# Unit 0's opening reordered on three engines, and the score mask moved from VectorE to TensorE

### Which function is being tuned?

```python
for l in range(DEPTH):                                  # DEPTH = 2, SEQ = 256, D_MODEL = 1024
    h = rms_norm(x, norm_mix[l])
    cols = h @ w_in[l]
    y_a = diff_attention(...)                           # 4 heads, CHUNK = 64, Q_BLOCK = 128
    y_b = s5_mixer(...)                                 # complex diagonal scan, gelu, GLU, norm
    y_c = rwkv7_mixer(...)                              # delta-rule state
    x = x + concatenate([y_a, y_b, y_c]) @ w_out[l]
    x = x + peer_ffn(rms_norm(x, norm_ffn[l]), ...)     # per token 8 heads x 16 expert rows of u and v

# diff_attention
s = jnp.where(k_chunk[None, :] <= q_chunk[:, None], s, -jnp.inf)
p = jax.nn.softmax(s, axis=-1)
a = p[:, :, 0] - lam_full * p[:, :, 1]
o = rms_norm(a @ v, subln) * (1.0 - lam_init)
# s5_mixer:    y = Re(x C) + d_skip * u ; yg = gelu(y) ; out = yg * sigmoid(yg @ w_glu + b_glu)
# rwkv7_mixer: y = layernorm(y) * ln_w + ln_b + sum(r * k * r_k) * v
```

### Which lines change?

On DVE in unit 0, the second half of the S5 scan comes ahead of the copies of RWKV's right side, `inverted("o")` comes ahead of the S5 skip term, and the bonus products (`r * k * r_k`) come behind `attended()` instead of within `products()`. On PE in unit 0, `right_side()` comes ahead of the level-5 product and `o_length()` ahead of `s5_output()`. ACT's scaled copy in `o_roots` becomes a function of its own, called at the same place. In every unit the -1e30 that masks a quarter or an eighth of the scores is no longer filled in by DVE; a second matmul with one contraction row (`head_ones[0:1, :]`, one on the first 64 columns, times -1e30) adds it in PSUM.

```diff
@@ DVE, every unit: score_max
-                        ins = V.memset(banks[m][0:CHUNK, :, kv - CHUNK:kv], -1e30)
-                    own.add(ins)
-                    dve.wait_ge(s_dve, own.count)
-                    for m in range(2):
@@ PE, every unit: score_pair
-                            last = mm(score_banks(n, (hp,), m)[:, j, :], qT[ms_, 2 * hp + j, :], kT[ms_, 2 * hp + j, 0:kv], start=True, stop=True)
+                            dst = score_banks(n, (hp,), m)[:, j, :]
+                            mm(dst, qT[ms_, 2 * hp + j, :], kT[ms_, 2 * hp + j, 0:kv], start=True, stop=False)
+                            last = mm(dst[:, kv - CHUNK:kv], head_ones[0:1, :], eps[0:1, 2:3].broadcast_to([1, CHUNK]), start=False, stop=True)
@@ DVE: products
-                    tt(rw["rp"][:, :, :], rr, rw["ep"][:, :, :], ALU.mult)
-                    own(tt(rw["k2"][:, :, :], rw["k2"][:, :, :], rr, ALU.mult))
-                    for b in range(2):
-                        ins = ts(rw["rk"][:, b, :], rw["k2"][:, b, :], col("rw_r_k", layer, b), None, ALU.mult)
-                    own.add(ins)
+                    own.add(tt(rw["rp"][:, :, :], rr, rw["ep"][:, :, :], ALU.mult))
+                    if n:
+                        bonus_products()
@@ DVE: first
                     combined(1)
+                    s5_scan(1)
                     right_side()
-                    s5_scan(1)
                     s5_back_re()
                     carried()
                     s5_back_im()
                     outputs_begun()
+                    inverted("o")
                     s5_skip()
-                    inverted("o")
                     attended()
+                    bonus_products()
                     outputs()
@@ PE: first
                     level_update(4)
+                    right_side()
                     level_product(5)
-                    right_side()
                     level_update(5)
...
                     solve_lower()
-                    pe.wait_ge(z_ok, 2)
+                    o_length()
                     s5_output()
-                    o_length()
                     spread("o")
                     outputs()
```

More of the change, by code:

```diff
@@ L267, in build_program @@
         small = sb("small", [P, 64])
-        eps = sb("eps", [P, 2])
+        eps = sb("eps", [P, 3])
         cum = sb("cum", [P, 2, P + 1])
@@ L633, in _ @@
             own.add(nc.gpsimd.memset(eps[:, 1:2], RW_EPS))
+            own.add(nc.gpsimd.memset(eps[:, 2:3], -1e30))
             own.add(nc.gpsimd.iota(ti[:], pattern=[[1, P]], base=0, channel_multiplier=0))
@@ L862, in o_squares, with o_scaled, o_roots @@
                     act.wait_ge(o_sq_ok, n + 1)
-                def o_roots():
+                def o_scaled():
                     own.add(A_(normed[:, n % 2, 512:1024], bank[3][:, :], ACT.Copy, scale=subln[:, layer:layer + 1]))
                     act.wait_ge(s_act, own.count)
+                def o_roots():
                     act.wait_ge(oss_ps, n + 1)
@@ L1005, in first @@
                     solved(1)
+                    o_scaled()
                     o_roots()
@@ L1445, in decay, with bonus_products @@
                     dve.wait_ge(cum_ok, n + 1)
+                def bonus_products():
+                    own(tt(rw["k2"][:, :, :], rw["k2"][:, :, :], rr, ALU.mult))
+                    for b in range(2):
+                        ins = ts(rw["rk"][:, b, :], rw["k2"][:, b, :], col("rw_r_k", layer, b), None, ALU.mult)
+                    own.add(ins)
                 def products():
```

### What does the profiler show before the change?

The page is one execution under the profiler, slowest core; times in us unless marked ns, Lnnn a source line. Parts: engine busy times, 40 slices in busy tenths (PEclk is TensorE's granted clock), DMA queues, the critical chain, the costliest instruction groups (busy, mean ns, idle before and its releaser), DMA issues. The chain is left out here.

```text
span 1763.1 us, 18075 instructions
## 1 busy us (share of the span) xinstructions
PE 1359.1 (77%) x5530; PEld 780.4 (44%) x5530; DVE 1340.3 (76%) x3353; ACT 405.2 (23%) x984; POOL 1127.9 (64%) x1043
## 2 busy tenths in 40 slices
PE   7987789687889389877997779878878747656657
PEld 6766544344366155445574444444446312222212
DVE  8949799883787879976758899977578686677553
ACT  5422123233111213323220222323021211001000
POOL 1005666776766857776666676767577666667664
PEclk9988899897989689988998889989889869987889
DMA  9469999999999999998999999999999999999998
GB/s 280 142 209 360 347 405 404 353 336 334 373 407 399 380 361 372 408 377 278 396 405 409 404 405 405 405 348 344 361 389 409 398 372 351 374 387 368 370 364 324
DMA packets 202147, 639.62 MB, mean 363 GB/s; under 512 B 22666, under 2 KB 39940, under 8 KB 202052
## 3 DMA queue, kind: packets, MB, share of 16 engines
q0 software_dynamic: 147728, 537.72, 79.6%
q1 hardware_dynamic: 49628, 99.92, 15.5%
q10 hardware_dynamic: 4696, 0.83, 0.2%
HBM read 637.35 MB, written 1.05 MB: 362 GB/s over the span
## 5 line engine op out<-in xcount | busy, mean ns | idle before, releaser
L669 POOL DMA_INDIRECT arena<-in_peer_u_dram,expert x512 | 564.7, 1103 | 335.8 <-issue 144.1
L669 POOL DMA_INDIRECT arena<-in_peer_v_dram,expert x512 | 555.4, 1085 | 270.9 <-issue 144.6
L2726 PE MATMUL bank<-arena,diag 128*128 128x512 f32 x768 | 448.2, 668 | 223.3 <-DMA arena<-in_peer_v_dram,expert 120.5
L2011 DVE SCALAR_TENSOR_TENSOR arena<-arena,normed 128x1024 f32<-128x1024 f32 x364 | 434.5, 1224 | 60.5 <-DMA arena<-in_peer_u_dram,expert 40.9
L2729 PE MATMUL bank<-arena,diag 128*128 128x512 f32 x768 | 430.4, 644 | 0.5 <-issue 0.5
L2726 PEld LDWEIGHTS bank<-arena,diag 128*128 128x128 f32 x768 | 143.6, 208 | 421.6 <-issue 386.5
L2729 PEld LDWEIGHTS bank<-arena,diag 128*128 128x128 f32 x768 | 160.0, 208 | 211.8 <-issue 211.8
L2009 DVE SCALAR_TENSOR_TENSOR arena<-arena,bank 128x1024 f32<-128x1024 f32 x148 | 175.6, 1218 | 78.0 <-DMA arena<-in_peer_u_dram,expert 53.6
L1158 ACT ACTIVATE diag<-ident,weight 128x128 f32<-128x128 f32 x384 | 129.8, 392 | 286.2 <-issue 107.8
L2022 DVE SCALAR_TENSOR_TENSOR x<-arena,weight,x 128x1024 f32<-128x1024 f32 x96 | 123.5, 1287 | 17.5 <-DMA arena<-in_peer_v_dram,expert 10.1
L2102 PEld LDWEIGHTS bank<-h_cm,wring 128*128 128x128 f32 x768 | 91.8, 196 | 12.2 <-issue 7.5
(11 more groups left out here) (494 smaller groups left out, 1531.3 us busy)
## 6 DMA issues: line engine op xcount, KB each, us to landing
wring<-in_w_in_dram SPq DMA_DIRECT2D x40, 1024.0 KB
wring<-in_peer_w_q_dram SPq DMA_DIRECT2D x25, 1024.0 KB
wring<-in_w_out_dram SPq DMA_DIRECT2D x16, 1024.0 KB
arena<-in_peer_u_dram,expert POOLq DMA_INDIRECT x512
arena<-in_peer_v_dram,expert POOLq DMA_INDIRECT x512
arena<-in_peer_w_q_dram SPq DMA_DIRECT2D x7, 1024.0 KB, 11.9
wring<-in_w_in_dram SPq DMA_DIRECT2D x4, 512.0 KB
x<-in_x_dram SPq DMA_DIRECT2D x2, 512.0 KB, 7.5
```

Of the source, the lines that this page charges most:

```text
L669: nc.gpsimd.indirect_dma_start(out=rows[g % RING], out_offset=None, in_=tables[kind], in_offset=bass.IndirectOffsetOnAxis(ap=expert[:, n % ...
L2011: ins = stt(row, row, 1.0, hb, ALU.mult, ALU.mult, accum_out=dots[:, slot:slot + 1])
L2726: half = mm(bank[6][:, :], d, row[:, 0:512], start=first, stop=end)
```

### What were the times without the change?

| what | value |
|---|---|
| time, median of 3 (lowest to highest) | 1761.47 us (1759.11 to 1763.06) |
| the profiled execution: its time, its span | 1764.95 us, 1763.1 us |
| PE, DVE, ACT, POOL busy, whole span | 1359.1, 1340.3, 405.2, 1127.9 us |
| HBM read over the span | 637.35 MB, 362 GB/s |
| last `combined` on DVE ends (timeline) | 81.88 us |
| DVE writes the sums that release the S5 readout (L1367) | 92.09 us, lasts 0.16 us |
| PE starts the output projection (first L2126) | 102.70 us |
| mask fills of unit 0 on DVE (L1406, two) | 71.25 us, 0.55 us together |
| DVE waits for PE before the second S5 turn (L1336) | 0.48 us, to 74.61 us |
| DMA share 170 to 500, 500 to 1000, 1000 to 1700 us | 0.97, 0.99, 0.98 |
| POOL idle before gathers until PE L2729, DVE L2011 released it | 79.9, 58.1 us |

### What was expected?

Unit 0's PE, DVE and ACT chain was taken to bound the kernel until the first gather, transfers after. Moves saving 3.6 us, less 1.0 for the mask, plus 1.4 for the clock, gave 4.0 us: 1757.5 us, range 1752.5 to 1762.

### Faster or slower?

The kernel now needs 0.61% more time.

The changed kernel took 1774.89 us, the kernel before 1763.06 us, medians of 37 runs each, taken side by side. The ratio is 1.0061, with a 95% interval of 1.0042 to 1.0079: about 11 us slower. Ratios leave out executions over 1.5% above the fastest of their kernel and are not quotients of the medians shown. Single executions scatter widely (37 us between the lowest and the highest of the kernel before, 27 us after), so stages are read from the traces and the end from the ratios. The profiled executions lie nearer to each other, with spans of 1767.2 us after and 1763.1 us before.

A forecast was written before the change was run, and what follows sets the result against it.

The forecast's parts named there:

- at most 1.3 us: Unit 0 on PE: 16 more mask records, priced like the 16 score records, cost at most 1.3 us; 1.0 us taken off.
- the later units hide: Units 1 to 3, behind the first gather: transfers bind (DMA share 0.97 and more), so savings there hide; no size given.
- a tail to 1764 us: Masking matmuls delay unit 0's inversion levels and later row matmuls that release gathers: 1764 us; slower by over 0.2%, chance 0.06.
- Scan first: Unit 0 on DVE: with the scan in a 1.60 us idle gap, the turned-back S5 tensors come some 1.5 us sooner.
- Lengths first: Unit 0: length sums, root and reciprocal, 2.6 us, move from behind the readout to DVE's S5 turning; perhaps 0.5 us lost.
- the clock: Unit 0, readout to outputs: if a partly closed PE gap holds the clock, up to 4 us less; a third counted, 1.4 us.
- A gain ahead of the gathers reaches the end: Unit 0 is alone until the first gather at 137.5 us, so a gain before it should reach the end nearly whole.

### Why was the prediction wrong?

The forecast was 1757.5 us, 1752.5 to 1762, with the reasoning that unit 0's new orders shorten the opening and that all else hides. The measured time is 1774.89 us, slower than before by 0.61% (interval 0.42 to 0.79%).

- **Main cause.** The mask as a one-row matmul behind each 64-row score matmul. By itself on the old kernel it made the kernel 0.98% slower (interval 0.60 to 1.36%), 1793.55 us against 1779.51 us. With the mask left to VectorE and only the orders changed, the kernel was 0.59% faster (0.25 to 0.93%). Unit 0's masks cost 0.45 to 0.63% of the time and those of units 1 to 3 0.57 to 0.75%, by two comparisons each.
- **The failed step: "at most 1.3 us" for the mask in unit 0.** The step priced a mask matmul by the score matmuls, which run back to back with one tile height (64 contraction rows) at 1.26 us for 16 records. It took no account of what stands next to what. With one-row and 64-row matmuls alternating, the stretch from the first score to the next work took 7.88 us in place of 1.19 us, that is 6.7 us more. Of these, 1.35 us are for the added matmuls as such: with 64 contraction rows like the scores, count, order and accumulation unchanged, the stretch was 2.54 us. Another 3.7 us are for the changes of height (8 pairs, 0.46 us dearer each at full clock), and the remaining 1.6 us for the clock, which fell to half inside the stretch. The low clock also slowed the inversion level behind it, whose first 8 records took 2.08 us in place of 1.16. To the end of unit 0's softmax work the loss is 8.0 us. So the count was the small part of it, about what the prediction had allowed.
- **The second failed step: the later units hide.** The prediction counted VectorE's savings in units 1 to 3 as hidden, which no run contradicts, and gave the added matmuls there no term but a tail to 1764 us. There are six more such stretches, 25.1 us together where they had been 5.9 us. Taking the masks off TensorE in these units alone brought the kernel from 1.0061 to 0.9986 of the time before, some 13 us; putting them only there cost 0.57% over the orders alone. So TensorE's time in these units does reach the end, high DMA share or not. With 64-row masks in these units in place of one-row masks the ratio was 0.9949 against 0.9998, so the changes of height are the likely cause there as well; single executions scatter too much to call it shown. By which wait it reaches the end is not shown either: POOL's idle time ahead of gathers until the PEER matmuls released it was 79.9 us before, 87.6 us in the changed kernel and 92.0 us in the faster kernel with the orders alone, one execution each.
- **Scan first: right.** The forecast was 1.5 us. From the end of the last combining step (VectorE's last softmax work) to the sums that release the readout it was 10.21 us before and 8.89 us after, 1.3 us less.
- **Lengths first, and the clock: about right in size.** The forecast was 2.1 us for the lengths, 3.6 us with the scan, and up to 4 us more if the clock holds, counted at a third. From the end of the combining to the output projection it was 20.82 us before and 13.29 us after, 7.5 us less, against 7.6 us forecast for a clock that holds; the readout took 1.95 us in place of 3.64, the spreading 1.16 in place of 2.08. The old orders with the mask moved, where readout and spreading also ran at full clock, took 17.23 us, and 13.27 us with the new orders at full clock. About 0.8 us of that difference of 4.0 us is again the clock, which fell just ahead of the projection (the steps between the spreading and the projection took 2.00 us in place of 1.21), so the orders are worth some 3.2 us and the clock some 4.4 us. That the new orders make the clock hold is not shown: it held at the readout in four of the six traces with them (3.53 and 2.75 us in the others) and in one of the two with the old ones.
- **From the opening to the gathers.** From the first score to the first gather the orders alone gained 6.7 us, and 8.3 us in the execution with VectorE's fills in unit 0 only, where the clock was full throughout. What the mask lost in unit 0 was equal to it (68.07 us before, 68.16 us after), which is why the first gather came at nearly the same time.
- **A gain ahead of the gathers reaches the end: held.** The orders alone gained 6.7 us by the first gather and 0.59%, some 10 us, at the end, with an interval (4 to 17 us) that holds the 6.7.

The parts add up within their intervals: -0.59% for the orders and +0.98% for the mask give +0.4%; measured +0.61%. Open remains that 64-row masks in all units came out at 1.0004 and the orders with no masks at 0.9941, while the same masks in units 1 to 3 only cost next to nothing (0.9949). The 1.35 us by which they lengthen unit 0's scores explain 0.1% of it; the intervals of the first two overlap slightly, and nothing was run to part chance from cause.

### What carries over to other kernels?

Price a small matmul by its neighbours: read the spacing of starts where two tile heights alternate, not the duration of equal ones in a row. A helper matmul of one contraction row between 64-row matmuls cost two changes of height here, 0.46 us a pair. Giving it the rows of its neighbours took that away from the stretch, but the fastest kernels measured were those with no mask on TensorE in unit 0 (0.9941 and 0.9949), where VectorE does the work in 0.55 us. And time apart what is bundled: here a gain of 0.6% was hidden by a loss of 1%.

### What did the runs show of the hardware that was not expected?

- A change between 64-row and one-row matmuls cost 0.23 us at full clock (a pair took 0.78 us, and 0.32 us with 64 rows for both). It was no dearer or cheaper where the score's partitions were 64 to 127 and the mask's was 0 than where both lay in the lower half: all pairs of the changed kernel at full clock have the same spacing of 0.77 to 0.78 us.
- A TensorE that shows busy 4.00 of 4.00 us had a mean granted clock of 0.58 in that window. In the window of the kernel with 64-row masks that holds its scores, just as fully busy but with 46 records in place of 15, the clock was 1.00. Busy time in such a profile is thus no sign that the clock will hold. Before the fall the engine had been alternating tile heights, and the clock fell there in three of three traces with such a stretch in unit 0 and in none of five without.
- Matmuls that add to what the one right ahead of them wrote came without a long wait: 16 such records of 64 rows lengthened the stretch by 1.35 us, 0.08 us each, as much as a score record of twice the columns.
